# GpSimd instead of ScalarE and VectorE makes the high and low halves of the weight blocks of the decoder's first product

## The chip, the core and the metric

The kernel runs on one core of one Trainium2 chip. Its engines here are TensorE (PE in the profile, with PEld for its weight loads), VectorE (DVE), ScalarE (ACT), GpSimd (POOL) and SyncE (SP, which issues the DMAs). The metric is the device time of one launch in microseconds (us), lower is better. Before the change it is 3266.66 us, the median of 3 runs (3263.08 to 3271.94). About 0.3%, some 10 us, is what a measurement of this kernel can tell from no change.

## What is computed

The reference has two parts. An encoder of two layers (a mixer with a spatial gate and a recurrent scan, an mLSTM mixer, and a convolutional feed-forward block in each) works on 256 context and 512 latent tokens of 1024 channels. Its 512 latent rows then go through a decoder of two layers (`second_block`), and the change is in this one:

```python
def hybrid_mixer(h, w_in, ...):
    proj = h @ w_in
    qkv, z_a, a_lg, b_lg, cf_val, cf_glu, z_b, gate_lg = jnp.split(proj, pts, axis=-1)
    qkv = jax.nn.silu(depthwise_conv_centred(qkv, qkv_conv_w))      # 5 taps
    ...                                                            # q, k normalised
    g = -jnp.exp(a_log) * jax.nn.softplus(a_lg + dt_bias)
    o = gated delta rule, forwards and backwards
    y_a = (rms_norm(o) * silu(z_a)) @ w_dn_out
    u = depthwise_conv_centred(cf_val * jax.nn.sigmoid(cf_glu), cf_conv_w) + cf_conv_b   # 31 taps
    ...
```

for each layer: `h = rms_norm(x, norm_w[l]); x = x + hybrid_mixer(h, ...)`.

## The kernel before, in words

**Products in three parts.** Channels lie on the 128 partitions, tokens along the row. All is float32, but TensorE multiplies in a shorter form (fp32r), so each operand is split into a high half (rounded to fp32r) and a low half (what is left), and a product is high x high + high x low + low x high. For weights this is done block by block. A block is 128 x 1024 values (512 KB) and holds the weights of one output tile of 128 channels; the tile is 24 matmuls of 512 columns (8 slices of the inner dimension, 3 parts).

**The ring.** SyncE loads blocks into a ring of four slots (`ring`, L306). It waits for `item_done`, which TensorE raises as the last matmul of a tile is done, so block i + 4 is loaded when tile i is through. `ring_low` has a low half for each slot; the high halves lie in four places in the arena (`wh_d` for the decoder's first product, `wh_b` for its later ones).

**Who splits.** There are two ways. In the encoder's first layers GpSimd does both halves: `split_block_pool` waits for the landing, copies with rounding (`tensor_scalar`, L332) and subtracts (`tensor_tensor`, L333), with a wait between the two. Elsewhere ScalarE makes the high half (`split_high_act`, L2087) and VectorE waits for it and subtracts (`split_low_dve`, L2092). TensorE waits for `split_ready` (or `first_split`, for a product's first three tiles). Each engine works its instructions off in the order in which they are written, so a split delays what is written behind it.

**The stage of the change.** `delta_in_pe`, `delta_in_act` and `delta_in_dve` compute the decoder's first product, 24 tiles in each layer:
- TensorE does tiles 0 to 2 together, slice by slice, as VectorE normalises the operand (`first_tiles_pe`, L400). Then it sums narrow strips for the decays (L2778), and goes on tile by tile (`split_product_pe`, L372). Between tiles it does small products: the decays' cumulated sums behind tile 5 (L2792), sums of squares behind tiles 4 to 11 (L2799), and behind tiles 15 to 18 the spreading of the inverse roots (L2810), with the turning of heads (L2821) behind 15, 16, 18 and 19.
- ScalarE, in iteration i, splits block i + 3 (high half), then waits for tile i and takes it from its bank (L2880 and L2881 for channels of q, k and v, L2883 and L2887 for the convolution's value and gate, L2878 at the end), and does the activations that belong there.
- VectorE, in iteration i, subtracts for block i + 3, then waits for the eviction and filters the tile (four filters, L2957), or multiplies value and gate (L2964); it takes its part of the decays (L2968 to L2973) and of the roots (the reciprocal L2988, L2993, which multiplies heads by their spread roots out of a bank), and in each iteration does as many taps of the 31-tap convolution (L2759) as the list `CONV_AT` says: one in the middle, 5 to 10 towards the end.

The blocks of this stage are 3 to 23; numbers of blocks and of tiles are the same. In layer 0 the blocks 0 to 2 were already split by GpSimd ahead of the stage (L3855), into another place (`wh_d_first`). In layer 1 blocks 0 and 1 are split in the last two iterations of layer 0's `join_act` and `join_dve`, and block 2 during the norm between the layers (`norm_roots_dve`, `meanwhile`).

**Phases.** `phase` makes all engines wait for one another. There is one ahead of layer 0's stage (L298 in the profile), and one behind each layer's stage. GpSimd has nothing to do between its last first-block split and the end but these.

Of the kernel before, what the change touches and what calls it, by code (L numbers as in the profile page):

```python
# [156 lines left out]
def build(nc, A, out, ctx):  # L157
# [2613 lines left out]
    def delta_in_pe(pe, l):  # L2771
        block_starts["delta", l] = pe.items

        def ab_strips():
            loaded(pe, 12 + 2 * l)
            for k in range(KD):
                j = k % 4
                ins = M.matmul(psum[6][32 * j:32 * j + 32, :], wab[:, k, :], hT[:, k, CTX:T], start=k < 4, stop=k >= 4)  # L2778
            ins.then_inc(ab_summed.sem, 1)

        def ab_turn():
            pe.wait_ge(ab_kept)
            for c in range(NL):
                ins = M.matmul(psum[4][:, 16 * c:16 * c + 16], sqb[1][:, P * c:P * c + P], row_sum[:, 0:16],
                               start=True, stop=True)
            ins.then_inc(ab_done.sem, 1)

        def cumulate():
            pe.wait_ge(gl_ready)
            for d in range(2):  # L2790
                g = gl[:, :, 4 * d:4 * d + 4]
                M.matmul(psum[6][:, 16 * d:16 * d + 16], incl_d[d], g, start=True, stop=True)  # L2792
                ins = M.matmul(psum[6][:, 32 + 16 * d:48 + 16 * d], ones, g, start=True, stop=True)
            ins.then_inc(cum_done.sem, 1)

        def sums(j):
            pe.wait_ge(sq_ready)
            for c in range(NL):
                ins = M.matmul(psum[7][:, 4 * j + c:4 * j + c + 1], sqb[j % 2][:, P * c:P * c + P], ones[:, 0:1],  # L2799
                               start=True, stop=True)  # L2800
            ins.then_inc(sq_used.sem, 1)

        def spread_roots(n):
            if n == 0:
                pe.wait_ge(roots_back)
            if n >= 2:
                pe.wait_ge(rt_read)
            for c in range(NL):
                at = 4 * HEADS[n] + c
                ins = M.matmul(ROOTS_BANK[n % 2][:, P * c:P * c + P], roots[:, at:at + 1].to_broadcast([P, P]), ident,  # L2810
                               start=True, stop=True)
            ins.then_inc(rt_done.sem, 1)

        def turn(n):
            j = 8 + n if n < 4 else n
            if n < 4:
                pe.wait_ge(v_ready)
            if n >= 2:
                pe.wait_ge(turn_read)
            for c in range(NL):  # L2820
                ins = M.matmul(TURN_BANK[n % 2][:, P * c:P * c + P], qkvT[:, j, P * c:P * c + P], ident,  # L2821
                               start=True, stop=True)
            ins.then_inc(turn_done.sem, 1)

        start = pe.items
        first_high = (lambda j, k: wh_d_first(j)[:, k // 2, P * (k % 2):P * (k % 2) + P]) if l == 0 else \
            (lambda j, k: wh_d[(start + j) % SLOTS][:, k * P:k * P + P])
        pe.wait_ge(tile_read, 2)
        tile_read.skip(pe, 1)
        first_tiles_pe(pe, first_high, part(hh_d, CTX), part(hl_d, CTX), LATENT, lambda j, seg: delta_first_bank[j],  # L2830
                       split_ready if l else first_split)
        pe.tiles += FIRST_TILES
        ab_strips()
        for i in range(FIRST_TILES, 24):
            split_product_pe(pe, 1, wh_d, part(hh_d, CTX), part(hl_d, CTX), LATENT)
            if i == 3:
                ab_turn()
            if i == 5:
                cumulate()
            if 4 <= i < 12:  # L2840
                sums(i - 4)
            if 15 <= i < 19:
                for n in range(2 * (i - 15), 2 * (i - 15) + 2):
                    spread_roots(n)
            if i in TURN_AFTER:
                for n in range(2):
                    turn(TURN_AFTER[i] + n)
        rt_read.skip(pe, 2)
        turn_read.skip(pe, 2)
# [4 lines left out]
    def delta_in_act(act, l):  # L2854
# [14 lines left out]
                .then_inc(turn_read.sem, 1)  # L2869

        for i in range(24):
            if i + FIRST_TILES < 24:
                split_high_act(act, first + i + FIRST_TILES, wh_d)
            act.wait_ge(item_done)
            bank = bank_of(act.tiles % 2, LATENT[0]) if i >= FIRST_TILES else delta_first_bank[i]
            m, j = conv_input(i), i - 2
            if i >= 20:
                ins = S.activation(zaT[:, i - 20, :], bank, ACT.Silu)  # L2878
            elif m is None:
                S.activation(fraw[i % 2][:, 2:2 + LAT], bank, ACT.Identity)  # L2880
                ins = S.activation(qkvT[:, j, :], bank, ACT.Identity, scale=cols("qkv_conv", 12 * (5 * l + 2) + j))  # L2881
            elif i % 2:
                ins = S.activation(cpad[m][:, 15:15 + LAT], bank, ACT.Identity)  # L2883
            else:
                if m >= 2:
                    act.wait_ge(val_used)
                ins = S.activation(sgb[m % 2], bank, ACT.Sigmoid)  # L2887
            ins.then_inc(tile_read.sem, 1)
            act.tiles += 1
            if i == 0:  # L2890
                act.wait_ge(ab_summed)
                S.activation(sqb[1], psum[6][:, :], ACT.Identity).then_inc(ab_kept.sem, 1)
            if 3 <= i <= 14:
                j = i - 3
                act.wait_ge(taps_ready)
                ins = S.activation(qkvT[:, j, :], qkvT[:, j, :], ACT.Silu)
                if j >= 8:
                    ins.then_inc(v_ready.sem, 1)
                else:
                    link(act, act_step, ins)  # L2900
                    if j >= 2:
                        act.wait_ge(sq_used)
                    S.activation(sqb[j % 2], qkvT[:, j, :], ACT.Square).then_inc(sq_ready.sem, 1)
            if i == 3:
                decays()
            if i == 8:
                act.wait_ge(cum_ready)
                S.activation(eG, Gc, ACT.Exp)
                S.activation(kdc, kdc, ACT.Exp)
                link(act, act_step, S.activation(dl, Gt, ACT.Exp))  # L2910
            if i == 14:
                act.wait_ge(ms_ready)
                S.activation(roots, roots, ACT.Sqrt).then_inc(root_ready.sem, 1)
            if i - 1 in TURN_AFTER:
                for n in range(2):
                    keep_turned(TURN_AFTER[i - 1] + n)
# [3 lines left out]
    def delta_operand_dve(dve, l, y):  # L2920
# [9 lines left out]
        if l == 0:  # L2930
            join_normed_dve(dve, LATENT, y, normed, low)
            return
        norm_roots_dve(dve, LATENT, KD, lambda: split_low_dve(dve, block_starts["delta", 1] + 2, wh_d))
        for k in range(KD + 1):
            if k < KD:
                normed(k)
# [1 line left out]
                low(k - 1)  # L2938

    def delta_in_dve(dve, l):  # L2940
        first = block_starts["delta", l]
        for q in range(2):
            V.memset(fraw[q][:, 0:2], 0.0)
            V.memset(fraw[q][:, LAT + 2:LAT + 4], 0.0)
# [2 lines left out]
            ins = V.memset(cpad[q][:, LAT + 15:LAT + 30], 0.0)  # L2947
        link(dve, dve_step, ins)
        for i in range(24):
            if i + FIRST_TILES < 24:  # L2950
                split_low_dve(dve, first + i + FIRST_TILES, wh_d)
            dve.wait_ge(tile_read)
            m, j = conv_input(i), i - 2
            if m is None and i < 20:
# [620 lines left out]
    def join_act(act, l):  # L3575
        later = block_starts["branch", l] + 22
        item_done.skip(act, 16)
        for n in range(KD):
            split_high_act(act, later + n, wh_b)
            act.wait_ge(part_made)  # L3580
            S.activation(hh_b[:, n, :], ymixT[:, n, :], ACT.Identity).then_inc(part_split.sem, 1)
        for n in range(KD):
            if KD + n < (14 if l else 16):
                split_high_act(act, later + KD + n, wh_b if KD + n < 14 else wh_d)
            x_square_act(act, n, LATENT)

    def join_dve(dve, l):
# [17 lines left out]
                mix_low(n - 1)  # L3605
        mix_low(KD - 1)
        for n in range(KD):
            if KD + n < (14 if l else 16):
                split_low_dve(dve, later + KD + n, wh_b if KD + n < 14 else wh_d)
            tile_ready(dve)  # L3610
            link(dve, joined, V.tensor_tensor(xT[:, n, CTX:T], xT[:, n, CTX:T], psum[n % 2][:, :], ALU.add))
            dve.e.sem_inc(to_act.sem, 1)
# [112 lines left out]
    def _(e):  # L3725
# [42 lines left out]
        for l in range(2):  # L3768
            if l == 0:
                second_root_act(act, LATENT)  # L3770
            else:
                norm_root_act(act, LATENT)
                split_high_act(act, block_starts["delta", 1] + 2, wh_d)
            delta_split_act(act, True, hh_d)
            blocks_from(act, block_starts["delta", l] + FIRST_TILES)
            delta_in_act(act, l)
            phase(act)
            delta_scan_act(act)
# [53 lines left out]
    def _(e):  # L3832
        pool = Engine("pool", e)
        def phases(n):
            for _ in range(n):
# [18 lines left out]
        phases(1)  # L3854
        split_first_pool(pool, block_starts["delta", 0], [wh_d_first(j) for j in range(FIRST_TILES)],  # L3855
                         lead=1, square=lambda t: t.rearrange("p (r c) -> p r c", c=CTX))
        phases(3)


def tiles_of(w, n=P):  # L3860
# [89 lines left out]
```

## Time and profile before

| | |
|---|---|
| median of 3 runs | 3266.66 us (3263.08 to 3271.94) |
| the profiled execution's own time | 3271.59 us |
| its span | 3269.8 us |
| mean granted TensorE clock | 0.959 |
| PE busy / DVE / ACT / POOL | 3016.9 / 1973.5 / 1153.7 / 387.1 us |
| the stage of layer 0, of layer 1 | about 2170 to 2356 us, 2716 to 2900 us |

The rows below come from the profiled execution, in us from its start. A row of a timeline gives start, duration, engine, line, operation, what it writes and reads, how many instructions in a row it stands for, and in brackets the engine's idle time ahead of it with what ended that. A pipelined instruction may start a little before the one ahead of it ends. The stretches about 2170 to 2356 and 2716 to 2900 are the two that the change touches.

### The profile page before, as it was taken

The page shows a single profiled execution, that of the slowest core. Times are in us where ns is not written, and L with a number is a line of the kernel's source. Part 1 is how long each engine was busy: PE and PEld are TensorE (multiplying, and loading weights), DVE is VectorE, ACT ScalarE, POOL GpSimd, SP SyncE. Part 2 cuts the span into 40 slices and gives each one's busy share as a digit, 9 for nine tenths or more (in the row PEclk, how much of TensorE's full clock was granted, in tenths as well). Part 3 has the DMA queues.
Part 4 walks back from the last instruction along what each step waited for, and adds up shares of the span by engine and source line. Part 5 has one row for each costly group of instructions (what it writes and reads, how often), then busy time and mean ns, then how long its engine had stood idle before and what let it go on. Part 6 is the DMA issues. An engine that isn't in the chain of part 4 may idle for free. (4 is left out here: it accounts for less than half of the span.)

```text
span 3269.8 us, 67589 instructions
## 1 busy us (share of the span) xinstructions
PE 3016.9 (92%) x29410; PEld 2488.6 (76%) x29410; DVE 1973.5 (60%) x3111; ACT 1153.7 (35%) x2190; POOL 387.1 (12%) x264
## 2 busy tenths in 40 slices
PE   6999799978899999999979999999888999988998
PEld 4778488867788887777767787878687787778777
DVE  3134755566777762284477987357767655766854
ACT  3111444433111131134553443236244424434342
POOL 1321000003444400154001000010000000000000
PEclk9999899989999999999998999989999999989999
DMA  8751000021212212212002332322101232210232
GB/s 316 255 220 50 2 4 5 4 85 33 63 59 64 64 58 66 64 50 65 1 1 66 96 96 84 103 78 78 52 4 40 84 91 66 71 40 4 65 89 79
DMA packets 62754, 230.19 MB, mean 70 GB/s; under 512 B 7456, under 2 KB 7968, under 8 KB 62240
## 3 DMA queue, kind: packets, MB, share of 16 engines
q1 hardware_dynamic: 62496, 226.36, 21.5%
q8 instruction: 210, 3.44, 0.4%
q14 instruction: 48, 0.39, 0.0%
HBM read 224.24 MB, written 2.10 MB: 69 GB/s over the span
## 5 line engine op out<-in xcount | busy, mean ns | idle before, releaser
L2028 DVE SCALAR_TENSOR_TENSOR arena<-arena,vec 128x512 f32<-128x512 f32 (+1 forms) x220 | 204.0, 944 | 25.5 <-DVE arena L2026 0.3
L2759 DVE SCALAR_TENSOR_TENSOR x_all<-arena,vec,x_all 128x512 f32<-128x512 f32 x240 | 180.0, 750 | 10.6 <-ACT arena L2878 3.7
L372 PE MATMUL bank<-h_high_ffn,w_high_ffn 128*128 128x256 f32 (+1 forms) x656 | 169.2, 340 | 13.5 <-ACT arena L1985 13.5
L372 PE MATMUL bank<-h_low,w_high_ffn 128*128 128x256 f32 (+1 forms) x656 | 168.7, 338 | 0.0
L372 PE MATMUL bank<-h_high_ffn,ring_low 128*128 128x256 f32 (+1 forms) x656 | 167.1, 335 | 0.0
L2145 DVE SCALAR_TENSOR_TENSOR arena<-arena,vec 128x512 f32<-128x512 f32 x176 | 132.4, 752 | 20.4 <-ACT arena L2105 14.9
L372 PEld LDWEIGHTS bank<-h_high_ffn,w_high_ffn 128*128 128x128 f32 x656 | 123.3, 188 | 27.1 <-issue 13.8
L2092 DVE TENSOR_TENSOR ring_low<-ring,w_high_b 128x1024 fp32r<-128x1024 f32 x72 | 87.9, 1223 | 92.8 <-ACT w_high_b L2087 92.4
L372 PE MATMUL bank<-h_high_d,w_high_d 128*128 128x512 f32 x336 | 138.0, 411 | 4.4 <-ACT arena L2883 4.4
L372 PE MATMUL bank<-h_high_b,w_high_b 128*128 128x512 f32 x320 | 130.2, 407 | 10.3 <-DVE h_low L3474 5.2
L372 PEld LDWEIGHTS bank<-h_low,w_high_ffn 128*128 128x128 f32 x656 | 125.2, 191 | 13.7
L372 PE MATMUL bank<-h_high_d,ring_low 128*128 128x512 f32 x336 | 135.4, 403 | 0.0
L372 PE MATMUL bank<-h_low_d,w_high_d 128*128 128x512 f32 x336 | 135.2, 402 | 0.0
L372 PEld LDWEIGHTS bank<-h_high_ffn,ring_low 128*128 128x128 f32 x656 | 123.6, 188 | 14.3
L2054 PE MATMUL bank<-h_high_ffn,w_high_ffn 128*128 128x512 f32 x328 | 129.8, 396 | 2.1 <-DVE ring_low L2092 2.1
L1564 DVE COPY_PREDICATED x_all<-arena,bank 128x256 f32<-128x256 uint32 x120 | 53.5, 446 | 128.9 <-PE bank L1318 128.9
L2998 PE MATMUL bank<-arena 128*128 128x128 f32 x736 | 117.1, 318 | 14.5 <-DVEq L298 5.6
L2056 PE MATMUL bank<-h_high_ffn,ring_low 128*128 128x512 f32 x328 | 129.4, 395 | 0.0
L2055 PE MATMUL bank<-h_low,w_high_ffn 128*128 128x512 f32 x328 | 129.0, 393 | 0.0
L372 PE MATMUL bank<-h_high_b,ring_low 128*128 128x512 f32 x320 | 128.1, 400 | 0.0
L372 PE MATMUL bank<-h_low,w_high_b 128*128 128x512 f32 x320 | 127.3, 398 | 0.0
L333 POOL TENSOR_TENSOR ring_low<-ring,w_high_ffn 128x1024 fp32r<-128x1024 f32 x47 | 125.0, 2660 | 3.9
(622 smaller groups left out, 8016.2 us busy)
## 6 DMA issues: line engine op xcount, KB each, us to landing
arena<-in_ada_w_dram SPq DMA_DIRECT2D x96, 512.0 KB, 6.1
ring<-in_ffn_up_dram SPq DMA_DIRECT2D x88, 512.0 KB, 3.5
ring<-in_d_branch_dram SPq DMA_DIRECT2D x56, 512.0 KB, 3.5
ring<-in_ffn_down_dram SPq DMA_DIRECT2D x48, 512.0 KB, 3.5
ring<-in_d_in_dram SPq DMA_DIRECT2D x32, 512.0 KB, 3.6
ring<-in_ab_in_dram SPq DMA_DIRECT2D x19, 512.0 KB, 7.2
ring<-in_c_in_dram SPq DMA_DIRECT2D x17, 512.0 KB, 3.6
ring<-in_d_join_dram SPq DMA_DIRECT2D x16, 512.0 KB, 3.5
```

What stands on the lines that cost most here:

```text
L333: G.tensor_tensor(square(wl), square(w), high.bitcast(F32), ALU.subtract).then_inc(done.sem, 1)
L372: ins = M.matmul(bank_of(tile % 2 if pair is None else pair, seg), w[:, at], x(k, seg), start=first, stop=last)
L1564: V.copy_predicated(X[:, 2 * s:2 * s + 2].rearrange("p j h t -> p h j t"), level_mask[lv].unsqueeze(1).unsqueeze(1).to_broadcast([P, 2, 2, ...
L2028: ins = V.scalar_tensor_tensor(y, a, w(dy, dx), y, ALU.mult, ALU.add)
L2054: M.matmul(bank, wh[:, at], xh, start=k == 0, stop=False)
L2055: M.matmul(bank, wh[:, at], xl, start=False, stop=False)
L2056: ins = M.matmul(bank, wl[:, at], xh, start=False, stop=k == KD - 1)
L2092: V.tensor_tensor(ring_low[slot][:, :], ring[slot][:, :], high[slot].bitcast(F32), ALU.subtract)\
L2145: ins = V.scalar_tensor_tensor(y, grid_at(t % 2, dy, dx), cols("ffn_conv", KF * (9 + 3 * dy + dx) + t), y, ALU.mult, ALU.add)
L2759: ins = V.scalar_tensor_tensor(y, halves2(cpad[i][:, tap:tap + LAT]), w, y, ALU.mult, ALU.add)
L2998: ins = M.matmul(dst[:, P * h:P * h + P], lhs(h), rhs(h), start=start, stop=stop)
```

## The change

GpSimd takes over blocks 3 to 23 of both layers and blocks 0 to 2 of layer 1. ScalarE's and VectorE's splits for them are removed, with the two in the join of layer 0 and the one in the norm between the layers. TensorE waits for `first_split` in both layers. GpSimd's program has, for layer 0: a phase, the 21 blocks, a phase; for layer 1: the first three blocks, the 21 blocks, a phase. The halves, and the places that they are put in, are as before.

```diff
         first_tiles_pe(pe, first_high, part(hh_d, CTX), part(hl_d, CTX), LATENT, lambda j, seg: delta_first_bank[j],
-                       split_ready if l else first_split)
+                       first_split)
...
         for i in range(24):
-            if i + FIRST_TILES < 24:
-                split_high_act(act, first + i + FIRST_TILES, wh_d)
             act.wait_ge(item_done)
...
-        norm_roots_dve(dve, LATENT, KD, lambda: split_low_dve(dve, block_starts["delta", 1] + 2, wh_d))
+        norm_roots_dve(dve, LATENT, KD)
...
         for i in range(24):
-            if i + FIRST_TILES < 24:
-                split_low_dve(dve, first + i + FIRST_TILES, wh_d)
             dve.wait_ge(tile_read)
...
-            if KD + n < (14 if l else 16):
-                split_high_act(act, later + KD + n, wh_b if KD + n < 14 else wh_d)
+            if KD + n < 14:
+                split_high_act(act, later + KD + n, wh_b)
...
-            if KD + n < (14 if l else 16):
-                split_low_dve(dve, later + KD + n, wh_b if KD + n < 14 else wh_d)
+            if KD + n < 14:
+                split_low_dve(dve, later + KD + n, wh_b)
...
                 norm_root_act(act, LATENT)
-                split_high_act(act, block_starts["delta", 1] + 2, wh_d)
             delta_split_act(act, True, hh_d)
-            blocks_from(act, block_starts["delta", l] + FIRST_TILES)
...
         split_first_pool(pool, block_starts["delta", 0], [wh_d_first(j) for j in range(FIRST_TILES)],
                          lead=1, square=lambda t: t.rearrange("p (r c) -> p r c", c=CTX))
-        phases(3)
+        for l in range(2):
+            first = block_starts["delta", l]
+            if l:
+                split_first_pool(pool, first, [wh_d[(first + j) % SLOTS] for j in range(FIRST_TILES)])
+            else:
+                phases(1)
+            split_pool(pool, 24 - FIRST_TILES, wh_d, first + FIRST_TILES)
+            phases(1)
```

## Rows read from the trace of the kernel before

**Rows 1.** The page: busy times, and the ring's loads (KB, us to landing)

```profile
PE 3016.9 (92%) x29410; PEld 2488.6 (76%) x29410; DVE 1973.5 (60%) x3111; ACT 1153.7 (35%) x2190; POOL 387.1 (12%) x264
...
ring<-in_d_in_dram SPq DMA_DIRECT2D x32, 512.0 KB, 3.6
```

**Rows 2.** Two stretches: PE, PEld, DVE, ACT, POOL busy; granted clock, DMA share, GB/s

```profile
2196.00:2200.00 4.00, 4.00 (x13) 3.12 (x12) 3.66 (x6) 3.07 (x4) 0.00 (x0) 0.57 0.05 22
2226.00:2292.00 66.00, 65.45 (x324) 54.25 (x322) 49.49 (x69) 38.05 (x54) 0.00 (x0) 1.00 0.27 80
```

**Rows 3.** What TensorE waited for, 2170 to 2357: total, times, longest

```profile
PE bank L2810 <- DVE arena L2993: 6.5, 3, 3.0
...
PE bank L372 <- ACT arena L2883: 2.1, 1, 2.1
PE bank L2792 <- DVE arena L2973: 1.7, 1, 1.7
PE bank L2821 <- ACT arena L2868: 1.2, 1, 1.2
```

**Rows 4.** The chain of waits in order of time: start, duration, what

```profile
2195.56 7.40 PE bank L372 x24
...
2330.86 16.80 PE bank L372 x72
```

**Rows 5.** Groups of instructions, shapes apart: count, busy us, mean ns of one

```profile
L2092 DVE TENSOR_TENSOR ring_low<-ring,w_high_d 128x1024 fp32r<-128x1024 f32 x45 | 54.9, 1221 | 30.5 <-ACT w_high_d L2087 30.3
...
L2087 ACT ACTIVATE w_high_d<-ring 128x1024 fp32r<-128x1024 f32 x45 | 47.5, 1056 | 43.1 <-DMA ring<-in_d_in_dram 23.6 <-DMA ring<-in_d_branch_dram 19.4
...
L333 POOL TENSOR_TENSOR ring_low<-ring,hf_parts 128x1024 fp32r<-128x1024 f32 x3 | 7.1, 2372 | 0.2
L332 POOL TENSOR_SCALAR hf_parts<-ring 128x1024 fp32r<-128x1024 f32 x3 | 3.1, 1050 | 387.8 <-DMA ring<-in_d_branch_dram 387.8
```

**Rows 6.** Timeline of ScalarE at layer 0's second eviction

```profile
2193.97 1.05 ACT L2087 ACTIVATE w_high_d<-ring 128x1024 fp32r<-128x1024 f32 x1
2194.92 0.59 ACT L2883 ACTIVATE arena<-bank 128x512 f32<-128x512 f32 x1
```

**Rows 7.** Timeline of VectorE in layer 0's stage

```profile
2212.95 1.23 DVE L2092 TENSOR_TENSOR ring_low<-ring,w_high_d 128x1024 fp32r<-128x1024 f32 x1 [3.62 <-ACT w_high_d L2087]
...
2234.51 3.11 DVE L2957 SCALAR_TENSOR_TENSOR arena<-arena,vec 128x512 f32<-128x512 f32 x4 [1.56 <-ACT arena L2881]
...
2240.95 3.12 DVE L2957 SCALAR_TENSOR_TENSOR arena<-arena,vec 128x512 f32<-128x512 f32 x4 [1.02 <-ACT arena L2881]
...
2281.30 0.35 DVE L2988 RECIPROCAL arena<-arena 128x32 f32<-128x32 f32 x1 [3.86 <-ACT arena L2913]
...
2292.54 1.22 DVE L2092 TENSOR_TENSOR ring_low<-ring,w_high_d 128x1024 fp32r<-128x1024 f32 x1
2293.68 1.28 DVE L2993 TENSOR_TENSOR arena<-arena,bank 128x512 f32<-128x512 f32 x2
...
2337.12 12.73 DVE L2759 SCALAR_TENSOR_TENSOR x_all<-arena,vec,x_all 128x512 f32<-128x512 f32 x16 [1.86 <-ACT arena L2878]
```

**Rows 8.** Timelines of VectorE and GpSimd in the encoder, where GpSimd splits

```profile
804.25 2.69 POOL L333 TENSOR_TENSOR ring_low<-ring,w_high_ffn 128x1024 fp32r<-128x1024 f32 x1
...
805.22 0.67 DVE L689 TENSOR_TENSOR h_all<-x_all,bank 128x512 f32<-128x512 f32 x1
805.82 1.67 DVE L686 TENSOR_TENSOR h_low<-h_all,h_high_ffn 128x512 fp32r<-128x512 f32 x1
...
846.14 7.82 DVE L2028 SCALAR_TENSOR_TENSOR arena<-arena,vec 128x256 f32<-128x256 f32 x10
...
865.02 10.29 DVE L2028 SCALAR_TENSOR_TENSOR arena<-arena,vec 128x256 f32<-128x256 f32 x10
```

**Rows 9.** Timeline of VectorE in the norm ahead of layer 0's stage

```profile
2166.53 0.69 DVE L663 TENSOR_TENSOR h_all<-h_all,bank 128x512 f32<-128x512 f32 x1 [1.09 <-PE bank L646]
```

**Rows 10.** Timeline of VectorE in the norm ahead of layer 1's stage

```profile
2717.88 0.69 DVE L2928 TENSOR_TENSOR h_low_d<-h_all,h_high_d 128x512 fp32r<-128x512 f32 x1
```

More of the change, by code:

```diff
@@ L2940, in delta_in_dve @@
     def delta_in_dve(dve, l):
-        first = block_starts["delta", l]
         for q in range(2):
```

## The prediction, made before any run of the changed kernel

> **What bounds the kernel now.** I read the page first: TensorE is busy 92% of the span, VectorE 60%, ScalarE 35%, GpSimd 12% [rows 1]. So GpSimd has room, and the relief is offered to two engines that are not the bound. What counts is the place, so next came the stretches in which the decoder's first product runs, once for each layer. The middle of this stage, from about its sixth tile on, has no idle time of TensorE to give (65.45 of 66 us busy [rows 2]), the second layer repeats the first, and at the clock that is granted there a tile can't be shortened from outside.
>
> The table of waits then names TensorE's idle time in the first layer's stage [rows 3]: 6.5 us in three pieces, the longest 3.0, for L2993 (VectorE scales a head by its spread roots), 2.1 us for the eviction L2883, 1.7 us for the decays' L2973. None waits for a split directly; the splits matter only as work queued ahead of what is waited for. TensorE's clock is a second cost of a wait: behind the wait for L2883 the granted share is 0.57 over 4 us, against 1.00 in the middle [rows 2], and the first product there takes 7.40 us where later ones take 5.60 (16.80 for three) [rows 4]. So such a wait costs itself and up to 1.8 us, and losing it could return both.
>
> **What is removed.** ScalarE loses 45 copies of 1.056 us and VectorE 45 subtractions of 1.221 us: 21 tiles of each layer's stage and three of the second layer's first tiles [rows 5]. Where they stand on a path:
> - In the first tiles' evictions ScalarE does a copy at 2193.97 ahead of L2883 [rows 6]. It takes 1.05 us and its successor starts 0.1 us before its end, so without it the eviction and the product behind it come 0.95 us sooner.
> - In the decays VectorE waits 3.62 us for ScalarE's copy, subtracts at 2212.95, and only then filters tile 4 [rows 7]. The copy is again 0.95 us of this path.
> - Before the first L2993 VectorE runs without a pause from the reciprocal at 2281.30 to L2993 at 2293.68, 12.38 us, with two subtractions in it, the second at 2292.54 [rows 7]. A subtraction takes 1.13 us of VectorE's sequence (2292.54 to 2293.68), so this chain loses 2.27 us.
> At the end of the stage VectorE filters from 2337.12 in one run, after waiting 1.86 us for an eviction [rows 7]; the last subtraction is before that wait, so nothing is gained there. In the next decoder layer's norm the subtraction at the reciprocal lies beside TensorE's spreading: 0.1 us at most, taken as 0.
>
> **What is added.** GpSimd gets the same 45 blocks at 1.05 us for the high half and 2.37 us for the low one when it is alone [rows 5], 2.69 us beside a busy VectorE [rows 8]: an estimated 3.5 to 3.9 us for a block. Tiles come every 6.44 us there (the filters of two tiles start 2234.51 and 2240.95 [rows 7]), and a block has to be ready three products after its slot was freed. The landing is 3.6 us after the issue [rows 1], so TensorE never waits for GpSimd: 3.6 + 3.9 is far below 3 x 5.60. Cost of the added work itself: 0, hidden by TensorE's products; without this cover it would be the 1.6 us by which 3.9 us exceeds the 2.3 us of the pair removed.
>
> **What the addition does to VectorE.** This is the term that decides. The page's groups don't show it; the encoder's layer 0 does. Ten filters of L2028 take 7.82 us in a turn where GpSimd splits nothing, and 10.29 us in one with a split inside [rows 8]: 2.47 us for each block, in nearly every turn. In that time VectorE's next instruction stands until GpSimd's subtraction is over. An instruction of VectorE with an operand in PSUM isn't held: L689, under a subtraction of GpSimd (804.25 to 806.94), takes its 0.67 us, and L686 behind it, both operands in SBUF, takes 1.67 us [rows 8] where the like L2928 takes 0.69 alone [rows 10]. The filters L2957 and L2759 have both operands in SBUF, so they are of the kind that waits; L2993 and L3611 read a bank and are not.
>
> The Trainium skill (SBUF — State Buffer, "SBUF: two separate sides") says that the ports VectorE and GpSimd share are held for a whole instruction and that the other is blocked fully. By that alone a block would cost up to 1.05 + 2.37 = 3.4 us and the sum below would be the third rival's; the trace has 2.47.
>
> Each block thus gives VectorE 1.13 us and takes up to 2.47, net +1.34, wherever VectorE has no pause. In the middle it has: four filters take 3.11 us and one conv tap 0.80 (12.73 for 16), with a block's 2.47 that is 6.4 us of the 6.44 [rows 7]. It keeps up, just; cost 0. The other places:
>
> 1. **First layer, norm before the stage.** GpSimd now takes block 3 right after the phase, at about 2164.3, while VectorE is in six small instructions (L631 to L637), the last done at 2165.44: behind them it waits 1.09 us for TensorE until 2166.53 [rows 9]. GpSimd's two instructions would hold them until about 2168.4, 3.0 us, of which 1.0 is covered by that wait. Cost 2.0 us, bounds 0 (small operands aren't held) and 2.4.
> 2. **First tiles to decays, in each layer.** Blocks 4 to 7 land in a cluster. Three subtractions go (3.4), four splits come (9.9): +6.5 us, against VectorE's pauses, 3.62 us in the longest [rows 7] and an estimated 6 in all; it comes to tile 4 about 0.3 us late. Block 8 lands as tile 4 is filtered: +2.47. Less the 0.95: +1.8 us in each layer. Bounds -0.95 (no meeting) and +2.8.
> 3. **Roots, in each layer.** Blocks land 3.6 us after a product's end; two fall into the 12.38 us without a pause: 4.94 - 2.27 = +2.67, and 0.3 for a filter that comes late to the reciprocal: +3.0 us. Bounds -1.5 (L2993 then waits for the eviction of its tile) and +4. L2993 is waited for by TensorE at once [rows 3].
> 4. **Second layer, norm.** Block 3 of it lands about 3.7 us after the last product and is subtracted 2716 to 2718.4; L2928 at 2717.88 has both operands in SBUF [rows 10]: +0.3 us, bounds 0 and 0.6. Waiting behind it is the first product.
> The ends of both stages cost 0: VectorE has 1.86 us of pause there and 1.13 freed, against 2.47.
>
> **Sum.** 2.0 + 0.3 + 2 x 1.8 + 2 x 3.0 = +11.9 us. I take the clock's part as 0: the waits stay, so the slow stretches stay. Against the profiled execution's own 3271.6 us (span 3269.8 and 1.8 around it) that is 3283.5; this execution lies 4.9 us above the median, so on the median the forecast is 3278.6 us.
>
> **Rivals.**
> - *The port is not met; the relief shows (faster).* If GpSimd's low halves fall into VectorE's pauses, every layer wins 0.95, 0.95 and 1.5 us: 6.8 us. It decides on the wait for L2883: that gap falls from 2.1 to 1.2 us, and the wait of 1.2 us in this stage (L2821 [rows 3]) is followed by products at full speed (2330.86 [rows 4]), so its slow stretch (1.8) and parts of two more may go, up to 4 us in a layer. Time 3252 to 3260. For it: the middle's filters end before the next block lands. Against it: the two decisive chains have no pause. Chance 0.13.
> - *Hidden (same).* Half the meetings are missed and half happen; what is left is the norm's 2 us and gains that pay it: 3267 to 3270. Chance 0.22.
> - *The port is the bound in the middle too (slower, more).* If each block costs VectorE the whole 3.4 us, it needs 7.3 us in a period of 6.44, and an estimated 8 tiles of each layer lose 0.8: 13 us more, 3291. This is the rule cited above as a mechanism of its own. Against it: 2.47 repeats through the encoder. Chance 0.13.
> - *The split isn't ready (the change doesn't do what it says).* GpSimd takes its blocks in order and passes a phase between; were it late, TensorE would show a wait for L333 in this stage. 3.9 us against 17 makes this 0.02, some 3285.
>
> **How the numbers follow.** The forecast has the remaining chance, 0.5. A measurement of this kernel can tell about 0.3% (9.8 us) from no change: 3256.9 and 3276.5 are the limits. Faster takes most of the first rival: 0.10. Same takes the second, the rest of the first and a quarter of the forecast's own, whose terms' bounds reach below +9.8: 0.22 + 0.03 + 0.12 = 0.37. Slower has what is left, 0.53. The range goes from 3262, which lets most of the first rival out, to 3292, which holds the port's case.
>
> **What would show it.** In the changed trace: L2087 and L2092 on the decoder's first product gone, 24 + 24 pairs at L332 and L333; four filters of L2957 in up to 5.6 us in place of 3.11, with single ones near 2.7 us; the wait for L2993 of 3.0 us grown to about 6; the wait for L2973 of 1.7 to 4 or more; the one for L2883 down to 1.2; the middle still at 6.44 us a tile. Wrong would be filters as fast as before, or the wait for L2993 shrunk: then the first rival holds. A middle above 6.6 us a tile would make it the port's.

## The result, and the profile after

The change costs time: 3297.89 us (median of 4 runs, 3291.61 to 3308.63) against 3267.12 us for the kernel before in the same session (3263.08 to 3271.94). The ratio is 1.009, 95% interval 1.0074 to 1.0106, so +24 to +35 us. The forecast was +11.9 us: the sign was right, and the time lies above the range (3262 to 3292). The profiled execution of the changed kernel took 3291.61 us, with a span of 3289.8.

The page of the changed kernel, against [rows 1] and [rows 5]: busy time of each engine, then the groups of VectorE's two filters and of GpSimd's high halves.

```profile
PE 3016.9 (92%) x29410; PEld 2487.6 (76%) x29410; DVE 2016.4 (61%) x3066; ACT 1106.7 (34%) x2145; POOL 563.8 (17%) x354
...
L2759 DVE SCALAR_TENSOR_TENSOR x_all<-arena,vec,x_all 128x512 f32<-128x512 f32 x240 | 231.6, 965 | 7.5 <-ACT arena L2876 0.6
...
L332 POOL TENSOR_SCALAR w_high_d<-ring 128x1024 fp32r<-128x1024 f32 x45 | 56.3, 1252 | 562.3 <-DMA ring<-in_d_branch_dram 385.3
...
L2952 DVE SCALAR_TENSOR_TENSOR arena<-arena,vec 128x512 f32<-128x512 f32 x96 | 111.5, 1161 | 26.0 <-ACT arena L2879 23.4
```

VectorE lost 54.9 us of subtractions [rows 5] and is busy 42.9 us longer than before: 97.8 us of standing inside its other instructions, 2.2 us for each of the 45 blocks. GpSimd's own 176.7 us (563.8 less 387.1) are 3.9 us a block, as estimated.

What TensorE waited for in the first layer's stage, 2165 to 2380 us (L2988, L2968 and L2881 are the L2993, L2973 and L2883 of before; [rows 3]):

```profile
PE bank L2810 <- DVE arena L2988: 9.7, 3, 6.1
PE bank L2792 <- DVE arena L2968: 8.5, 1, 8.5
...
PE bank L646 <- DVE small L640: 2.5, 1, 2.5
PE bank L372 <- ACT arena L2881: 1.2, 1, 1.2
```

The wait for the roots went from 3.0 to 6.1 us, that for the decays from 1.7 to 8.5, that for the eviction from 2.1 to 1.2. The second layer has the same rows (8.7, 6.1 and 1.2). TensorE never waits for L333: the blocks are ready in time.

VectorE from the first tiles to the decays' code L2968:

```profile
2198.34 0.84 DVE L2959 TENSOR_TENSOR arena<-arena 128x512 f32<-128x512 f32 x1 [7.16 <-ACT arena L2881]
2199.38 8.30 DVE L2952 SCALAR_TENSOR_TENSOR arena<-arena,vec 128x512 f32<-128x512 f32 x4 [0.20 <-ACT arena L2879]
2207.61 0.18 DVE L2963 TENSOR_TENSOR arena<-bank,arena 128x32 f32<-128x32 f32 x1
2207.71 2.53 DVE L2757 TENSOR_SCALAR x_all<-arena,vec 128x512 f32<-128x512 f32 x1
2210.16 5.91 DVE L2952 SCALAR_TENSOR_TENSOR arena<-arena,vec 128x512 f32<-128x512 f32 x4
2215.98 1.53 DVE L2759 SCALAR_TENSOR_TENSOR x_all<-arena,vec,x_all 128x512 f32<-128x512 f32 x1
2217.43 7.80 DVE L2952 SCALAR_TENSOR_TENSOR arena<-arena,vec 128x512 f32<-128x512 f32 x4
...
2225.36 0.19 DVE L2968 SCALAR_TENSOR_TENSOR arena<-arena 128x32 f32<-128x32 f32 x1
```

Four filters that take 3.11 us alone take 8.30, 5.91 and 7.80. From 2198.34 to 2225.36 VectorE has no pause but one of 0.20 us. GpSimd in the same stretch:

```profile
2197.60 1.05 POOL L332 TENSOR_SCALAR w_high_d<-ring 128x1024 fp32r<-128x1024 f32 x1 [28.00 <-DMA ring<-in_d_in_dram]
2198.73 2.71 POOL L333 TENSOR_TENSOR ring_low<-ring,w_high_d 128x1024 fp32r<-128x1024 f32 x1
2201.41 1.49 POOL L332 TENSOR_SCALAR w_high_d<-ring 128x1024 fp32r<-128x1024 f32 x1
2202.98 2.69 POOL L333 TENSOR_TENSOR ring_low<-ring,w_high_d 128x1024 fp32r<-128x1024 f32 x1
...
2215.51 1.46 POOL L332 TENSOR_SCALAR w_high_d<-ring 128x1024 fp32r<-128x1024 f32 x1 [1.57 <-DMA ring<-in_d_in_dram]
...
2220.88 1.06 POOL L332 TENSOR_SCALAR w_high_d<-ring 128x1024 fp32r<-128x1024 f32 x1 [1.18 <-DMA ring<-in_d_in_dram]
```

Six blocks, 4 to 9, lie under VectorE's stretch. The chain of waits has the single filters there (start, duration):

```profile
2199.38 2.62 DVE arena L2952
...
2202.03 1.42 DVE arena L2952
...
2203.47 2.76 DVE arena L2952
```

The first stands through L333 of 2198.73 and ends at 2202.00, 0.56 us after that ends; the second stands through the rest of L332 and ends at 2203.45, again 0.55 us behind L332; and so on. **VectorE gets one filter through between two instructions of GpSimd.** While GpSimd works without a pause, VectorE does two filters, 1.5 us of work, in the 4.2 us of a block: 2.7 us are lost, 2.0 of them under the low half and 0.65 under the high one. L2963, which reads a bank, is not held inside L333 (0.18 us).

The Trainium skill (SBUF — State Buffer, "SBUF: two separate sides") says that the pair of ports that VectorE and GpSimd share is locked for a whole instruction, and that the engine that comes second blocks fully. The trace agrees: a filter of 0.76 us takes 2.62 and 2.76 us under L333. What the prediction drew from it, 3.4 us a block, leaves out the filter that passes in between.

Behind the long wait TensorE runs slower. Its busy time and granted clock from L2792 through the small products behind the decays, then in the next product:

```profile
2225.60:2229.20 3.60, 3.59 (x17) 0.50 0.00 0
2229.20:2236.10 6.90, 6.90 (x24) 0.79 0.00 0
```

And the same two stretches of the kernel before:

```profile
2217.60:2219.50 1.90, 1.90 (x17) 1.00 0.55 216
2219.50:2226.60 7.10, 7.10 (x25) 0.76 0.00 0
```

The small products take 3.6 us in place of 1.9: the clock is at its lower level (0.50, 1.2 GHz) after 8.5 us of standing, and still at the upper one (2.4 GHz) after 1.7.

The middle did not move. There the filters fill the period, with no cost; VectorE in it:

```profile
2257.44 3.76 DVE L2952 SCALAR_TENSOR_TENSOR arena<-arena,vec 128x512 f32<-128x512 f32 x4
2261.13 2.86 DVE L2759 SCALAR_TENSOR_TENSOR x_all<-arena,vec,x_all 128x512 f32<-128x512 f32 x1
2263.91 3.77 DVE L2952 SCALAR_TENSOR_TENSOR arena<-arena,vec 128x512 f32<-128x512 f32 x4
```

A tile is 6.47 us here (2263.91 less 2257.44).

Before the roots' code VectorE takes 15.24 us from the reciprocal (2291.47) where it took 12.38 [rows 7]:

```profile
2291.47 0.35 DVE L2983 RECIPROCAL arena<-arena 128x32 f32<-128x32 f32 x1 [1.48 <-ACT arena L2911]
2291.74 9.07 DVE L2759 SCALAR_TENSOR_TENSOR x_all<-arena,vec,x_all 128x512 f32<-128x512 f32 x6
2300.72 0.69 DVE L2959 TENSOR_TENSOR arena<-arena 128x512 f32<-128x512 f32 x1
2301.45 5.34 DVE L2759 SCALAR_TENSOR_TENSOR x_all<-arena,vec,x_all 128x512 f32<-128x512 f32 x6
2306.71 1.27 DVE L2988 TENSOR_TENSOR arena<-arena,bank 128x512 f32<-128x512 f32 x2
```

### The profile page after: what moved, and what is told of

Same layout as the page of the kernel before. It is cut to its first block, busy times and chain, and to the rows that moved or that the text cites. A ratio compares the mean times of both kernels' runs of the same rounds, so it can differ in the third digit from the quotient of the medians.

```text
span 3289.8 us, 67714 instructions
## 1 busy us (share of the span) xinstructions
PE 3016.9 (92%) x29410; PEld 2487.6 (76%) x29410; DVE 2016.4 (61%) x3066; ACT 1106.7 (34%) x2145; POOL 563.8 (17%) x354
## 4 chain that ended last, share of the span: by engine, by line
PE 75%; DVE 17%; ACT 3%; issue 2%; DMA 1%; SPq 1%; PEldq 0%; PEld 0%; DVEq 0%; ACTq 0%
PE bank L372 25%; PE bank L432 7%; DVE x_all L2759 5%; PE bank L2993 3%; PE bank L3559 3%; DVE arena L2952 3%; PE bank L1318 3%; PE bank L3544 3%; PE bank L1895 3%; PE bank L2054 2%; PE bank L2056 2%; PE bank L2055 2%; PE bank L400 2%; PE bank L1374 1%; DMA arena<-in_ada_w_dram 1%
## 5 line engine op out<-in xcount | busy, mean ns | idle before, releaser
L2759 DVE SCALAR_TENSOR_TENSOR x_all<-arena,vec,x_all 128x512 f32<-128x512 f32 x240 | 231.6, 965 | 7.5 <-ACT arena L2876 0.6
L332 POOL TENSOR_SCALAR w_high_d<-ring 128x1024 fp32r<-128x1024 f32 x45 | 56.3, 1252 | 562.3 <-DMA ring<-in_d_branch_dram 385.3
L2145 DVE SCALAR_TENSOR_TENSOR arena<-arena,vec 128x512 f32<-128x512 f32 x176 | 132.3, 752 | 20.4 <-ACT arena L2105 14.9
L332 POOL TENSOR_SCALAR w_high_ffn<-ring 128x1024 fp32r<-128x1024 f32 x47 | 58.7, 1248 | 491.9 <-DMA ring<-in_ffn_up_dram 491.9
L2952 DVE SCALAR_TENSOR_TENSOR arena<-arena,vec 128x512 f32<-128x512 f32 x96 | 111.5, 1161 | 26.0 <-ACT arena L2879 23.4
```

Source lines behind the costliest of these rows:

```text
L332: link(pool, pool_step, G.tensor_scalar(high, square(w), 1.0, 0.0, ALU.mult, ALU.add))
L2145: ins = V.scalar_tensor_tensor(y, grid_at(t % 2, dy, dx), cols("ffn_conv", KF * (9 + 3 * dy + dx) + t), y, ALU.mult, ALU.add)
L2759: ins = V.scalar_tensor_tensor(y, halves2(cpad[i][:, tap:tap + LAT]), w, y, ALU.mult, ALU.add)
L2952: ins = V.scalar_tensor_tensor(y, fraw[i % 2][:, tap:tap + LAT], cols("qkv_conv", 12 * (5 * l + tap) + j), y, ALU.mult, ALU.add)
```

## Experiments

Two words come back below. VectorE is *held* for the time that one of its instructions stands while GpSimd works. The *relief* is what TensorE wins because a copy of ScalarE or a subtraction of VectorE no longer stands ahead of the instruction that it waits for.

All kernels below but the first are built from the kernel before, with a table that says who makes block b (0 to 23) of layer l: `"pool"` GpSimd both halves, `"ad"` ScalarE and VectorE as before, `"high"` GpSimd the high half and VectorE the low one, `"low"` ScalarE the high one and GpSimd the low one. Their lines are shifted: the decays' code is L3013 or L3017, the roots' L3033 or L3037, the eviction L2923 or L2925, a subtraction by VectorE L2792.

Profiled executions of one kernel differ by some us before the stage is reached (the first product of layer 0 starts 2.8 to 9.3 us later than in the profile of before, whatever the kernel). So beside the timed difference the table has **stage offsets**: start of a tile's product, less the start of its stage's first product, less the same for the kernel before, in us, layer 0 / layer 1. Tile 4 lies behind the eviction L2883, tile 7 behind the decays, "end" behind the roots.

| kernel | tile 4 | tile 7 | end | ends' sum | timed, us (95%) |
|---|---|---|---|---|---|
| the change | -2.0/-2.4 | 6.3/7.1 | 9.8/12.7 | 22.5 | +29.4 (24, 35) |
| e1_again | -2.4/-2.4 | 6.9/7.0 | 10.8/12.7 | 23.5 | +29.4 (25, 34) |
| e2_early | -2.0/-2.2 | 6.4/7.3 | 6.4/7.5 | 13.9 | +17.0 (12, 22) |
| e3_mid | 0.0/0.2 | 0.0/-1.4 | -1.6/0.1 | -1.5 | -1.3 (-4, 2) |
| e4_late | 0.2/-1.1 | 0.2/-1.1 | 3.8/3.7 | 7.5 | +9.2 (5, 13) |
| e5_high | -2.5/-2.5 | -2.9/-2.8 | -2.2/-0.6 | -2.8 | -2.3 (-5, 1) |
| e6_low | -1.1/-0.9 | 5.4/5.5 | 6.7/8.2 | 14.9 | +18.0 (13, 22) |
| e7_reorder | -2.5/-2.2 | -5.0/-4.8 | -6.2/-6.0 | -12.2 | -10.5 (-14, -7) |
| e8_four | -2.4/-2.4 | 0.7/0.8 | 0.7/2.3 | 3.0 | +0.7 (-2, 4) |
| e9_eviction_only | -2.5/-2.4 | 0.2/0.2 | 0.1/0.3 | 0.4 | +0.3 (-3, 4) |
| e10_subtract_only | 0.0/0.1 | -0.1/-1.5 | -2.8/-4.4 | -7.2 | -3.9 (-7, -1) |
| e11_exempt | -2.2/-2.2 | 0.8/0.8 | -0.7/0.9 | 0.2 | +1.3 (-3, 6) |
| e12_reorder_more | -2.4/-2.1 | -5.0/-4.8 | -8.2/-6.3 | -14.5 | -10.1 (-15, -6) |

(Timed: the ratio less 1, times 3269 us. The kernel before had a median of 3270.68 us in the runs beside e1 to e4, 3271.26 beside e5 to e8, 3268.72 beside e9 to e12.) For the change and e2, the norms ahead of the stages come on top, about 2 us, read below.

### e1_again: the changed kernel once more

> The changed kernel once more, for its scatter and a second profile. Theory A (GpSimd holds VectorE at the shared port, and VectorE's chains to the decays and to the roots have no pause): the two waits of TensorE come back with the same sizes (8.5 us for the decays, 6.1 us for the roots, in each layer), each stage is 11 to 13 us longer than before, and the whole is 20 to 30 us longer. Theory C (what lies above the 24 us of the two stages is TensorE's granted clock elsewhere): an execution that is slower than the first profiled one has the same two waits, and its extra time in stretches with a lower granted clock outside the two stages.

3299.37 us, ratio 1.009 (1.0077 to 1.0103). The same waits: 8.8 and 8.6 us for the decays, 6.1 for the roots, 1.2 for the eviction. The profiled execution (3301.0 us) is 9.4 us longer than the first one's 3291.61; the two stages make 1.0 of it (23.5 less 22.5). The rest lies outside them, with a granted clock of 0.95 between the stages where it was 0.96: this agrees with Theory C, that an execution can be longer elsewhere by its clock. Whether that also makes the changed kernel's time longer than the pieces read below is not shown.

### e2_early, e3_mid, e4_late: the change in thirds

```diff
+    MODE = lambda l, b: "pool" if (3 if l == 0 else 0) <= b <= 9 else "ad"   # e2_early
+    MODE = lambda l, b: "pool" if 10 <= b <= 16 else "ad"                    # e3_mid
+    MODE = lambda l, b: "pool" if 17 <= b else "ad"                          # e4_late
```

> GpSimd makes both halves only of blocks 3 to 9 of layer 0 and 0 to 9 of layer 1; ScalarE and VectorE make the others, at their old places. Theory A: this holds the norm's meeting (+1.65 us) and the decays' (+6.5 and +7.1 us, with the 2 us won at L2883 inside): about +15 us on before, the wait for the decays 8.5 us in each layer, the wait for the roots back at 3.0 us. Theory B (it is GpSimd's latency: TensorE or VectorE waits for a block that is late): TensorE shows a wait for L333 in these tiles.

> GpSimd makes both halves only of blocks 10 to 16 of each layer. Theory A: VectorE has pauses there and the pair of GpSimd costs it about 2.5 us for 1.1 us of relief in a period of 6.44 us, so TensorE's tiles keep coming every 6.44 us: 0 to +2 us on before (block 16 may run into the last filters ahead of the roots). The port's rule taken in full (3.4 us for each block) would make the tiles 0.8 us longer, 5 us in each layer, +10 us.

> GpSimd makes both halves only of blocks 17 to 23 of each layer. Theory A: the wait for the roots is 6.1 us in place of 3.0, with the slow clock behind it 3.5 to 5.6 us in each layer: +7 to +10 us on before, the decays' wait back at 1.7 us. If the parts are independent, this and the two others add up to the change's own 24 us of the two stages; if lateness is carried from one part into the next, they add up to less.

Ratios 1.0052 (1.0037 to 1.0068), 0.9996 (0.9987 to 1.0005) and 1.0028 (1.0015 to 1.004). The parts make 25 us of the change's 29. Each has its own wait and leaves the others as they were. In e2 the decays' wait is 8.6 us and the roots' 3.0; in e4 the decays' is 1.7 and the roots' 6.0; in e3 both are as before. The waits of e2, then of e4, in the first layer's stage:

```profile
PE bank L2832 <- DVE arena L3013: 8.6, 1, 8.6
```

```profile
PE bank L2850 <- DVE arena L3033: 9.5, 3, 5.9
```

So the cost has two places and the middle is free.

### e5_high, e6_low: which half costs

```diff
+    MODE = lambda l, b: "high"                                               # e5_high
+    MODE = lambda l, b: "low"                                                # e6_low
```

> GpSimd makes only the high halves (1.05 us each); VectorE keeps all subtractions. Theory A (the cost is GpSimd's low half, which holds VectorE's work for about 2.5 us a block, taken one after the other where VectorE has no pause): VectorE keeps its 1.13 us a block and is held at most about 1 us more, so the waits for the decays and for the roots stay within 1.5 us of 1.7 and 3.0; the wait for the eviction L2883 falls from 2.1 to 1.2 us and with it the slow stretch, 2 us or more in each layer: 3260 to 3272 against a kernel before of 3268. Rival B (any work of GpSimd beside VectorE costs alike, whatever its operands): 1.1 / 3.5 of the whole change's cost, +9 us, and waits of 4 and 4.5 us. Rival C (the cost is that a block is ready later than it was, not VectorE's time): about nothing, since the high half comes as early as before.

> ScalarE makes the high halves as in the kernel before; GpSimd makes only the low halves, VectorE none. Theory A: nearly the whole cost of the change is back, +18 to +30 us, the waits for the decays' code at 7 to 9 us and for the roots at 5.5 to 6.5; the wait for the eviction L2883 stays at 2.1 us. Rival B (GpSimd's high half costs as much as its low one): a clearly smaller loss, under +15. Rival C (readiness, not VectorE's time): a loss in which TensorE waits for the split itself.

High halves alone: 3269.05 us, ratio 0.9993 (0.9984 to 1.0002); low halves alone: 3288.4 us, ratio 1.0055 (1.0041 to 1.0068). The waits of the first layer's stage in e5, then in e6:

```profile
PE bank L2850 <- DVE arena L3033: 7.2, 3, 3.7
...
PE bank L2832 <- DVE arena L3013: 1.3, 1, 1.3
PE bank L374 <- ACT arena L2923: 1.2, 1, 1.2
```

```profile
PE bank L2850 <- DVE arena L3033: 8.3, 3, 4.7
PE bank L2832 <- DVE arena L3013: 6.3, 1, 6.3
...
PE bank L374 <- ACT arena L2923: 2.3, 1, 2.3
```

The low half carries most of it. Rival B falls by the two runs together, -2.3 against +18.0 us; the +15 that its expectation named lies inside e6's interval (13 to 22) and decides nothing. Rival C falls because TensorE waits for a split in neither. The -2.3 of e5 has the relief in it: the stage is 2.9 and 2.8 us ahead at tile 7 and loses 0.7 and 2.2 us from there to its end. The roots' wait of 4.7 us in e6 lay below what Theory A expected, and both halves together cost more than the low ones, 7.6 us by offsets and 11 by the times. The trace gives a reason for a part of this: in an unbroken run of GpSimd the high half holds a filter too, the 0.65 us seen above. My picture of the low half as the whole cost was too simple.

Both runs say something on the clock as well. In e6 the eviction still comes late, and yet the product behind its wait of 2.3 us is at full speed in both layers, where behind 2.1 us it was slow in the kernel before [rows 2]:

```profile
2199.00:2204.86 5.86, 5.86 (x27) 1.00 0.08 34
```

In e5 the product behind the decays' wait of 1.3 us (1.4 in layer 1) is slow in both layers, as it was before: 7.4 us, with a granted clock of 0.57 over 4 us.

### e8_four: do VectorE's pauses take up the cluster of four?

```diff
+    MODE = lambda l, b: "pool" if 4 <= b <= 7 else "ad"
```

> GpSimd makes only blocks 4 to 7 of each layer, the cluster of which the prediction said that VectorE's pauses take it up; blocks 8 and 9 and all later ones stay with ScalarE and VectorE. The prediction's step: the wait for the decays' code at about 2 us, loss +1 us at most. Theory A (GpSimd takes these blocks without a pause and VectorE works through all of it, so each is worth 2.57 - 1.13 = 1.4 us on the chain, and the filters are late before the fifth): 8.6 - 2 x 1.4 = about 5.7 us of wait in each layer, less the relief at L2883: +6 to +10 us.

3272.01 us, ratio 1.0002 (0.9993 to 1.0011). The wait for the decays is 3.3 us, not 5.7 and not 2. My expectation of 5.7 miscounted: blocks 8 and 9 are subtracted behind tiles 5 and 6, so with ScalarE and VectorE they are not ahead of the decays at all. They cost their whole hold there, 2 x 2.65 = 5.3 us, and 8.6 - 5.3 = 3.3. The prediction's step for the four (a loss of 1 us at most) was right, on VectorE too:

```profile
2199.13 8.44 DVE L2997 SCALAR_TENSOR_TENSOR arena<-arena,vec 128x512 f32<-128x512 f32 x4
...
2216.53 3.11 DVE L2997 SCALAR_TENSOR_TENSOR arena<-arena,vec 128x512 f32<-128x512 f32 x4
...
2219.77 0.19 DVE L3013 SCALAR_TENSOR_TENSOR arena<-arena 128x32 f32<-128x32 f32 x1
```

In this execution the stage began 3.36 us later than before, so L3013 at 2219.77 is 2216.41 on the clock of before, where it was at 2217.34: 0.9 us sooner (the prediction: 0.3 late less 0.95). Yet tile 7 comes 0.7 us later. TensorE, freed at the eviction, is 2.4 us early; it stands 3.3 us in place of 1.7, and its small products behind (L2839, eight of them) take 1.85 us in place of 1.03.

### e7_reorder: the relief without GpSimd; e9, e10 its two parts; e12 one step more

```diff
+    ACT_LATER, DVE_LATER = ((1, 4), (4, 16))     # e7; e9: ((1, 4), ()); e10: ((), (4, 16))
 # ScalarE, tile i
-            if i + FIRST_TILES < 24:
+            if i + FIRST_TILES < 24 and i not in ACT_LATER:
                 (copy of block i + 3)
             act.wait_ge(item_done)
             ... (eviction of tile i)
+            if i in ACT_LATER:
+                (copy of block i + 3)
 # VectorE, tile i: the same with DVE_LATER; the subtraction goes behind the decays' or the roots' code
 # e12: at i == 16, blocks 18 and 19 both
```

> The kernel before with its own engines; only the order on two queues is changed: ScalarE copies blocks 4 and 7 after the eviction that the copy stood ahead of, VectorE subtracts blocks 7 and 19 after the code that TensorE waits for. It is the relief of the change without GpSimd. Theory A: the wait for L2883 falls from 2.1 to 1.2 us and its slow stretch goes (2 us or more a layer), the wait for the decays falls by up to 0.9, the one for the roots by up to 1.1: 4 to 9 us faster, 3259 to 3264. Rival D (the relief is worth nothing, since TensorE catches up later at the clock): within 2 us of the kernel before.

> Of the reordering only ScalarE's part: its copies of blocks 4 and 7 stand behind the evictions. VectorE's order is that of the kernel before. If the gain of the reordering (12 us) comes from the slow stretch behind L2883: products 4 and 5 of each layer come 2.2 to 2.5 us sooner against the stage's first product, and the stage ends 2 to 3 us sooner; if the copy of block 7 delays the subtraction of block 7 and with it the decays, their wait grows to about 3.5 us and the gain is gone by product 6. In all -2 to -6 us, or 0 in the second case.

> Of the reordering only VectorE's part: its subtractions of blocks 7 and 19 stand behind the code that TensorE waits for. The wait for the decays falls from 1.7 to 0.6 or less, the one for the roots from 3.0 to about 1.9 us, the wait for L2883 stays 2.1: 2 x 1.1 in each layer, -4 to -5 us; with the other part it should make the reordering's -12 within 2 us, if the parts add up.

> The reordered kernel with one more subtraction moved: VectorE subtracts block 18 too behind the first of the codes that scale a head. Its chain from the reciprocal to that code is 1.13 us shorter; the wait of TensorE there, 1.8 us, falls to about 0.7: up to 1.1 us more in each layer, 3256 to 3259. If TensorE's next wait (2.1 us, for the eviction and the code behind it) takes it back, the same time as the reordered kernel; if block 18 then comes too late for its product, TensorE shows a wait for the subtraction and the time is 1 to 3 us longer.

**e7 beats both kernels:** 3258.79 us against 3271.26, ratio 0.9968 (0.9957 to 0.998); that is more than expected, and Rival D falls. e9: 3267.58 us against 3268.72, ratio 1.0001 (0.999 to 1.0012). e10: 3265.95 us, 0.9988 (0.9979 to 0.9997). The stage offsets say why the parts don't add up (0.4 and -7.2 against -12.2). In e9 the 2.5 us won at the eviction are gone at tile 7, since the decays' code comes when it came: the wait there grows from 1.7 to 2.7 us, and the slow stretch behind it with it. In e10 the decays' wait did not fall to 0.6 us, as I expected, but stayed at 1.6 and 1.7: VectorE's filters of tile 4 still wait for the eviction that ScalarE's copy of block 7 stands ahead of. In e7 both come sooner and the wait shrinks to 0.7 us. e9's rows for the small products and the product behind the decays' wait (busy time, clock):

```profile
2220.90:2223.80 2.90, 2.89 (x17) 0.64 0.11 42
2223.80:2231.60 7.80, 7.80 (x26) 0.70 0.00 0
```

and e7's:

```profile
2218.10:2220.00 1.90, 1.90 (x17) 1.00 0.74 190
2220.00:2225.70 5.70, 5.70 (x28) 1.00 0.07 29
```

At the clock's upper level all through, e7 saves a second slow stretch: the product of tile 6 takes 5.70 us, not the 7.25 of the chain before. e12 shortened the first wait for the roots by 0.4 us in each layer (from 1.8 and 1.7 to 1.4), not to the 0.7 expected. It ends the stage of layer 0 1.9 us sooner than e7 does, most of it because the 32 small products behind that wait take 3.8 us in place of 5.5, but only 0.3 us in layer 1, where e7's were fast already. Its time is the same (3258.66 us, 0.9969, 0.9955 to 0.9983).

### e11_exempt: the change without the blocks that meet a chain

```diff
+    MODE = lambda l, b: "ad" if b in (3, 8, 9, 17, 18, 19, 20) else "pool"
```

> The change without six blocks: blocks 3, 8 and 9 and blocks 17 to 20 of each layer stay with ScalarE and VectorE, GpSimd makes the other 34 of 45 (block 3 counted in both layers). Theory A (only the blocks that meet a stretch of VectorE without a pause cost; two before the decays, two or three before the roots, one in the norm): 0 to +5 us of the change's +29, the wait for the roots at 3.0, the decays at 3.3. Theory E (the cost is spread over all blocks): 34 of 45 of it, about +22 us.

(The count in that text is wrong: seven blocks of each layer are exempt, and GpSimd makes 31 of 45; spread evenly that would be +20 us.) 3267.85 us, ratio 1.0004 (0.999 to 1.0017). On balance 31 of the 45 blocks cost nothing (the relief at the eviction, 2.2 us at tile 4, is in that balance); the other 14 carry the loss. The waits are those of e8 and of the kernel before:

```profile
PE bank L2850 <- DVE arena L3033: 6.5, 3, 3.0
...
PE bank L2832 <- DVE arena L3013: 3.2, 1, 3.2
```

## Why the prediction was right in sign and short in size

- **The mechanism** (VectorE's work with both operands in SBUF stands while GpSimd splits; 2.47 us a block): right, 2.65 measured. It is not the subtraction alone, as the prediction has it: GpSimd's copy holds a filter too, for 0.65 us of the 2.65.
- **The middle, 0:** right (e3: ratio 0.9996). The third rival, the port as the bound there, is refuted: a tile takes 6.47 us there, not above 6.6.
- **Item 1, norm of layer 0, +2.0:** right. L634 and L636, two operations on 128 x 4, took 0.97 and 2.20 us, and TensorE's wait there is 2.5 us where the like wait is 0.9 in kernels that leave block 3 to VectorE: +1.6.

```profile
2166.21 0.97 DVE L634 SCALAR_TENSOR_TENSOR small<-small 128x4 f32<-128x4 f32 x1
...
2167.41 2.20 DVE L636 SCALAR_TENSOR_TENSOR small<-small 128x4 f32<-128x4 f32 x1
```

- **Item 4, norm of layer 1, +0.3:** about right. The first L2926 is held (1.87 us), and the third L2921 starts 4.67 us behind L740 (2730.31 less 2725.64) where it was 4.13: +0.5.
- **Item 3, roots, +3.0 a layer:** nearly right. The chain from the reciprocal grew by 2.86 us (forecast 2.67), the wait to 6.1 (forecast about 6). From tile 7 to the end the layers lost 3.5 and 5.6 us: layer 1 was undersized by 2.6. The three waits are the same in both layers (3.0, 2.1 and 1.4 us before; 6.1, 2.1 and 1.4 after), so the difference is TensorE's clock, most of it at one place. The product of tile 18, behind the second of them, took 5.8 us in layer 1 before (granted clock 1.00) and 6.8 after (0.85); in layer 0 it was slow before already, 6.9 us (0.83), and took 6.1 after (0.95).
- **Item 2, first tiles to decays, +1.8 a layer, is the step that failed:** 6.3 and 7.1 us. Two of its terms were wrong.
  - (a) The overlap: it let one block (8) meet the last filters; with VectorE already late, block 9 met them too, 2.65 us. L2968 is 8.02 us later than L2973 was, 4.8 us after the 3.19 us by which this stage began late, against 1.8.
  - (b) The clock, "I take the clock's part as 0: the waits stay, so the slow stretches stay". The prediction itself let two of the waits grow. The longer wait for the decays made a slow stretch of its own: the small products took 3.6 us in place of 1.9. In layer 1 the product of tile 6 became slower as well, 8.35 us in place of 7.38. The eviction's slow stretch did go.

  In layer 0 (a) makes 3.0 us and (b) 1.7, together 4.7, or 6.5 with the 1.8 forecast. In layer 1 the slower product adds about 1. "Less the 0.95" was right: this relief did reach VectorE (e8). TensorE's own gain at the eviction, 2.0 and 2.4 us by tile 4, only became a longer wait for the decays, as e9 shows by itself. (Four splits of 9.9 us for three subtractions of 3.4, against pauses of 6, leave VectorE 0.5 us late and not the 0.3 that the prediction writes; it changes nothing here.)

Summed, the measured pieces are 22.5 us in the stages (e1: 23.5) and some 2.1 in the norms, 24.6 to 25.6, at the lower end of the timed 24 to 35. Where the other few us would be, if they are there, no run shows: outside the stages the executions scatter by as much. The two profiled executions of the changed kernel are 20.0 and 29.4 us longer than that of the kernel before, with stages that differ by 1.0 us.

Item 2's upper bound, +2.8 a layer, was too low for the reason in (a): the bound should have been all blocks whose landing falls before the end of the chain *as delayed*.

## What to carry to other kernels

Work moved to GpSimd cost VectorE, here, the time that GpSimd was at it less one VectorE instruction for each of GpSimd's (4.2 us a block less two filters of 0.76), and only where VectorE's instructions had no operand in PSUM. It is free where VectorE has that much slack in a period (e3), and falls whole on the end of a chain without a pause, where being late draws in the next block as well. Before moving work to another engine, look at what stands ahead of the instruction that TensorE waits for: putting two copies and two subtractions of each layer behind it gave 0.3% with the engines as they were. Successive waits of one engine are one thing: a gain at the first is kept only if what ends the second comes sooner too.

## What the runs showed that was not expected

- TensorE's clock behind a wait does not follow from the wait's length alone. At the eviction the product behind 1.2 us was at full speed in every run; behind 2.1 to 2.3 us it was slow in both layers of the kernel before, of e3 and of e10, slow in layer 0 only of e4, and fast in both layers of e6. At the decays the product of tile 6, from the start of its first matmul to the end of its last, was fast (5.8 us) behind 0.7 us in both layers of e7 and e12. Behind 1.3 us (e5) it was slow, 7.4 us, in both. Behind 1.6 to 1.7 us it was slow in both layers of the kernel before and of e4, but in layer 0 only of e3 and of e10. A wait between 1.3 and 2.3 us may cost 1.5 us more or nothing.
- The gain of e7 (12.2 us by offsets) is 5.4 us more than its parts' sum. At tile 7 it is 8.6 us more (9.8 against 1.2): e9 leaves a wait of 2.7 us with a slow stretch behind it in both layers, e10 one of 1.7 us with a slow stretch in layer 0. Of this 3.2 us are lost again at the roots, where e7 gains 2.4 us and e10 5.6.
- GpSimd is slowed as well: its high half takes 1.05 us when alone, 1.25 in the mean here and up to 1.5 beside VectorE.
